# Opening of a diffusion mixer layer: tiles of x by groups of four, half of them normalised on GpSimd, weights stored by partition

### Which function is being tuned?

```python
mod = silu(c) @ w_mod + b_mod;  shift, scale, gate = split(mod, 3)
h = layernorm(x) * (1 + scale) + shift
qa, ka, va, za, qr, kr, vr, zr = split(h @ w_in)
# (A) differential attention, 8 heads; latent tokens use rotary and also read cached keys and values
oa = (softmax(q1 k1^T / 8) - lam * softmax(q2 k2^T / 8)) v
oa = (rmsnorm(oa) * subln_g * (1 - lam_init) * silu(za)) @ w_pa
# (B) retention over chunks of 128, forward and backward
orr = (layernorm(of + ob) * ret_gn_g * silu(zr)) @ w_pr
ga, gr = split(sigmoid(h @ w_gate + b_gate))
y = layernorm(alpha * x + gate * ((ga * oa + gr * orr) @ w_out)) * ln_g + ln_b
```

### Which lines change?

- x goes by groups of four tiles ("quads"), latent first: quads 1, 2, 3, 4 before attention and the context quad 0 within head 0's attention, as "x" units of four transposes whose results VectorE scales.
- The first eight x tiles are asked for at the start, together with the modulation weights; the next six once the modulation matmuls are done, into the memory of modulation weights; the last six once the second quad is transposed.
- PSUM blocks are 128x512 (four tiles) instead of 128x256, given to ScalarE or VectorE by a table. GpSimd normalises 8 of the 20 tiles, and takes roots for two tiles at a time.
- Ten units of head 0 come before attention instead of seven; the cached keys are taken last instead of first in each group of steps.
- Nothing in the opening waits any more for the loads of nine small constants of the decays, and the row load for the gates comes later.
- All weights but w_out are stored so that each partition's part of a load is one run of memory.

```diff
@@ -68,12 +68,12 @@
...
-    d.wmod = din("w_mod", [D, 3 * D])
+    d.wmod = din("w_mod", [6, 128, 8, 512])
...
-    d.wa = din("wa", [8, D, WA_COLS])
-    d.wr = din("wr", [8, D, WR_COLS])
-    d.wg = din("wg", [8, D, 512])
+    d.wa = din("wa", [8, 128, 8, WA_COLS])
+    d.wr = din("wr", [8, 128, 8, WR_COLS])
+    d.wg = din("wg", [8, 128, 8, 512])
...
@@ -191,14 +195,14 @@
 
 
     st = Arena(nc, at_E, p2.cur)
-    t.XT = [st.alloc(f"XT{i}", [128, D]) for i in range(3)]
     sx = Arena(nc, at_QD, at_QD + 12 * KB)
-    t.XT += [sx.alloc(f"XT{i}", [128, D]) for i in range(3, 6)]
     sg = Arena(nc, at_gate, at_gate + 8 * KB)
-    t.XT += [sg.alloc(f"XT{i}", [128, D]) for i in range(6, 8)]
+    t.XT = [(sg if i in (3, 7) else st if i > 3 else sx).alloc(f"XT{i}", [128, D]) for i in range(NX)]
     sw = Arena(nc, at_oagT, at_oagT + 24 * KB)
     t.wm = [sw.alloc(f"wm{i}", [128, 8, 512], BF16) for i in range(3)]
     t.wm.append(Arena(nc, TOP - 8 * KB, TOP).alloc("wm3", [128, 8, 512], BF16))
+    sw = Arena(nc, at_oagT, at_oagT + 24 * KB)
+    t.XT += [sw.alloc(f"XT{i}", [128, D]) for i in range(NX, 14)] + t.XT[4:6] + t.XT[0:4]
...
+QUADS = (1, 2, 3, 4, 0)
+BLOCK_ENGINE = ("ADADAAAA", "AAAAAAAA", "AADAADDA", "AAADDADA")
+START_UNITS = (("v", 1), ("qr", 1), ("kr", 1), ("z", 1), ("kr", 2), ("v", 2), ("qr", 2), ("kr", 3), ("v", 3), ("kr", 4))
+POOL_NORMS = (0, 3, 5, 6, 9, 11, 13, 14)
...
 def sp_start(nc, d, t, s):
     sp = nc.sync
...
     sp.dma_start(out=t.ident, in_=d.ident).then_inc(s.id_ld, 16)
     for g in range(20):
-        if g == 2:
-            sp.wait_ge(s.wm_ld0, 16)
-        if g == 4:
-            sp.wait_ge(s.wm_ld2, 16)
+        if g == 8:
             sp.dma_start(out=t.ropeC[:, 0:1024], in_=d.ropeC[:, 0:1024]).then_inc(s.rope_ld0, 16)
             sp.dma_start(out=t.ropeS[:, 0:1024], in_=d.ropeS[:, 0:1024]).then_inc(s.rope_ld0, 16)
-        if g == 12:
+            sp.wait_ge(s.mod_mm, 1)
+        if g == 14:
             sp.dma_start(out=t.ropeC[:, 1024:2048], in_=d.ropeC[:, 1024:2048]).then_inc(s.rope_ld1, 16)
             sp.dma_start(out=t.ropeS[:, 1024:2048], in_=d.ropeS[:, 1024:2048]).then_inc(s.rope_ld1, 16)
-        if g >= NX:
-            sp.wait_ge(s.x_tr, 4 * ((g - NX) // 2 + 1))
-        sp.dma_start(out=t.XT[g % NX], in_=d.xs[g * 128:(g + 1) * 128, :]).then_inc(ld[g % NX], 16)
-    sp.wait_ge(s.x_tr, 40)
+            sp.wait_ge(s.x_tr, 16)
+        row = QUADS[g // 4] * 512 + g % 4 * 128
+        sp.dma_start(out=t.XT[g], in_=d.xs[row:row + 128, :]).then_inc(x_ld(s, g), 16)
+    sp.wait_ge(s.u_pe, U2[0, "x", 7] + 1)
     sp.dma_start(out=t.gate_bc, in_=d.bgrow).then_inc(s.row_ld, 16)
 
 
...
 def pool_start(nc, d, t, s):
...
-    wv = d.wmod.rearrange("(kt p) c -> p kt c", p=128)
     wm_ld = (s.wm_ld0, s.wm_ld1, s.wm_ld2, s.wm_ld3)
     for blk in range(4):
-        pool.dma_start(out=t.wm[blk], in_=wv[:, :, blk * 512:(blk + 1) * 512]).then_inc(wm_ld[blk], 16)
+        pool.dma_start(out=t.wm[blk], in_=d.wmod[blk]).then_inc(wm_ld[blk], 16)
...
-    for g in range(4):
-        root(g)
+    root(nc, t, s, 0)
+    pool_norm(nc, t, s, 0)
+    root(nc, t, s, 1)
+    pool_norm(nc, t, s, 3)
+    root(nc, t, s, 2)
+    pool_norm(nc, t, s, 5)
+    root(nc, t, s, 3)
+    pool_norm(nc, t, s, 6)
+    rope(nc, t, s, 0, "qr", 1)
+    root(nc, t, s, 4)
+    pool_norm(nc, t, s, 9)
+    root(nc, t, s, 5)
+    pool_norm(nc, t, s, 11)
+    rope(nc, t, s, 0, "kr", 1)
+    root(nc, t, s, 6)
+    pool_norm(nc, t, s, 13)
+    root(nc, t, s, 7)
+    pool_norm(nc, t, s, 14)
...
-    for p in range(10):
-        for g in (2 * p + 4, 2 * p + 5):
-            if g < 20:
-                root(g)
-        if p == 5:
-            load_wa(nc, d, t, s, 1)
-        for kind, a in units_behind(p):
-            if kind in ("qr", "kr"):
-                rope(nc, t, s, 0, kind, a)
+    root(nc, t, s, 8)
+    rope(nc, t, s, 0, "kr", 2)
+    rope(nc, t, s, 0, "qr", 2)
+    rope(nc, t, s, 0, "kr", 3)
+    root(nc, t, s, 9)
+    rope(nc, t, s, 0, "kr", 4)
+    load_wa(nc, d, t, s, 1)
...
+def root(nc, t, s, p):
+    pool = nc.gpsimd
+    u = p % (NX // 2)
+    pool.wait_ge(s.ln_stat, 6 * p + 6)
+    if p >= NX // 2:
...
+def pool_norm(nc, t, s, g):
+    u = g % NX
+    nc.gpsimd.wait_ge(s.ln_rs, 4 * (g // 2) + 4)
+    nc.gpsimd.tensor_scalar(out=t.XT[g], in0=t.XT[g], scalar1=t.rsl[u], scalar2=t.nbl[u], op0=ALU.mult,
+                            op1=ALU.add).then_inc(s.xn_p, 1)
...
+def act_blocks(nc, t, s, q):
+    act = nc.scalar
+    for kt in range(8):
+        if BLOCK_ENGINE[q][kt] == "A":
+            act.wait_ge(s.x_tr, 8 * q + kt + 1)
+            act.activation(out=hcols(t, kt, QUADS[q] * 512, 512), in_=t.PS[:, (8 * q + kt) % 6, :], func=AF.Identity,
+                           scale=t.scale1T[:, kt, 1:2], bias=t.shiftT[:, kt, 1:2]).then_inc(s.hT_a, 1)
...
+        act.dma_start(out=o, in_=i).then_inc(s.dec_ld, 16)
+    norm(nc, t, s, 1)
+    norm(nc, t, s, 2)
...
-                silu_tanh(nc, t, s, 0, a)
+    act_blocks(nc, t, s, 0)
+    norm(nc, t, s, 4)
+    norm(nc, t, s, 7)
+    act_blocks(nc, t, s, 1)
+    norm(nc, t, s, 8)
+    silu_tanh(nc, t, s, 0, 1)
+    norm(nc, t, s, 10)
+    act_blocks(nc, t, s, 2)
+    norm(nc, t, s, 12)
+    norm(nc, t, s, 15)
+    act_blocks(nc, t, s, 3)
+    norm(nc, t, s, 16)
+    norm(nc, t, s, 17)
...
 def pe_start(nc, d, t, s):
...
+    def block(q, kt, pair):
+        n = 8 * q + kt
+        if n >= 6 and pair == 0:
+            wait_block(pe, s, (n - 6) // 8, (n - 6) % 8)
+        for i in (2 * pair, 2 * pair + 1):
+            ins = pe.transpose(t.PS[:, n % 6, i * 128:(i + 1) * 128], t.XT[4 * q + i][:, kt * 128:(kt + 1) * 128], t.ident)
+        if pair:
+            ins.then_inc(s.x_tr, 1)
+    def pairs(q, pair):
+        wait_norms(pe, s, 4 * q + 2 * pair + 1)
+        for kt in range(6):
+            block(q, kt, pair)
+    def blocks(q):
+        for pair in range(2):
+            pairs(q, pair)
+    def rest(q):
+        for kt in (6, 7):
+            block(q, kt, 0)
+            block(q, kt, 1)
...
@@ -549,19 +660,28 @@
...
-        if j in (7, 11):
-            turn(1, j // 4 - 1)
     ins.then_inc(s.mod_mm, 1)
-    for k in (2, 3):
-        turn(1, k)
-    for p in range(2, 10):
-        for k in range(4):
-            turn(p, k)
-        for kind, a in units_behind(p):
-            pe.wait_ge(s.hT_a, len(ACT_BLOCKS) * 2 * (a + 1))
-            pe.wait_ge(s.hT_d, len(DVE_BLOCKS) * 2 * (a + 1))
-            for x in range(PARTS):
-                unit_part(nc, t, s, 0, kind, a, x)
+    blocks(0)
+    rest(0)
+    pe.wait_ge(s.wa_ld0, 16)
+    unit("v", 1)
+    unit("qr", 1)
+    pairs(1, 0)
+    unit("kr", 1)
+    pairs(1, 1)
+    rest(1)
+    unit("z", 1)
+    pairs(2, 0)
+    unit("kr", 2)
+    unit("v", 2)
+    pairs(2, 1)
+    rest(2)
+    unit("qr", 2)
+    blocks(3)
+    rest(3)
+    unit("kr", 3)
+    unit("v", 3)
+    unit("kr", 4)
 
 
...
-FIRST_UNITS = ((), (("kr", 1), ("qr", 1), ("v", 1)), (("kr", 2), ("v", 2)), (("kr", 3),), (("kr", 4),))
-HEAD_UNITS = AHEAD_UNITS + OWN_UNITS
+FIRST_OWN = (("z", 2), ("v", 4)) + tuple(("x", kt) for kt in range(8)) + (("k", 0), ("q", 0), ("v", 0), ("z", 0))
...
+NORM_AT = {1: 18, 2: 19}
...
-        todo = [("own", h) + x for x in own]
+        todo = [("own", h) + x for x in (own if h else first)]
...
-    if kp == 0:
+    if kp == 8:
         return t.ckT[:, h, j * 128:(j + 1) * 128], t.cvb[:, j, h, 0:129]
-    c = 4 + (kp - 1) * 2 + j
+    c = 4 + kp * 2 + j
     return t.kT[i][:, c * 128:(c + 1) * 128], t.vS[i][:, c, 0:129]
...
-    if kind == "v":
+        if (h, kind, a) == (0, "x", 0):
+            wait_norms(pe, s, 19)
+        if h == 0 and kind != "x" and a == 0:
+            pe.wait_ge(s.u_dve, U2[0, "x", 7] + 1)
+    if kind == "x":
+        for i4 in (2 * x, 2 * x + 1):
+            ins = pe.transpose(PS[:, b, i4 * 128:(i4 + 1) * 128], t.XT[16 + i4][:, a * 128:(a + 1) * 128], t.ident)
+    elif kind == "v":
...
+    if kind == "x":
+        dve.tensor_scalar(out=t.hTa[:, a, 0:512], in0=PS[:, b, :], scalar1=t.scale1T[:, a, 0:1], scalar2=t.shiftT[:, a, 0:1],
+                          op0=ALU.mult, op1=ALU.add).then_inc(s.u_dve, 1)
+    elif kind == "q":
...
+        if gs in NORM_AT:
+            norm(nc, t, s, NORM_AT[gs])
...
     consts = _consts()
+    rows = lambda w: np.ascontiguousarray(w.reshape(-1, 8, 128, w.shape[-1]).transpose(0, 2, 1, 3))
```

More of the change, by code:

```diff
@@ L162, in alloc_tiles @@
     t.nbl = [nbl[:, i] for i in range(NX)]
+    t.mean2 = [mv[:, 2 * i:2 * i + 2, 0] for i in range(NX // 2)]
+    t.var2 = [mv[:, 2 * i:2 * i + 2, 1] for i in range(NX // 2)]
+    t.rsl2 = [rsl[:, 2 * i:2 * i + 2, 0] for i in range(NX // 2)]
+    t.nbl2 = [nbl[:, 2 * i:2 * i + 2, 0] for i in range(NX // 2)]
     p2a = Arena(nc, BIG + 64 * KB, BIG + 88 * KB)
@@ L288, in alloc_sems @@
     s.x_ld7 = sem("x_ld7")
+    s.x_ld8 = sem("x_ld8")
+    s.x_ld9 = sem("x_ld9")
+    s.x_ld10 = sem("x_ld10")
+    s.x_ld11 = sem("x_ld11")
```

(157 more changed lines are left out.)

75 lines of the change are left out of this document (31 added, 44 removed).

### Where does the old version spend its time?

The page is one execution under the profiler, slowest core; times in us unless marked ns, Lnnn a source line. Parts: engine busy times, 40 slices in busy tenths (PEclk is TensorE's granted clock), DMA queues, the critical chain, the costliest instruction groups (busy, mean ns, idle before and its releaser), DMA issues.

```text
span 1072.4 us, 26708 instructions; the slowest of 8 cores (1065.1 to 1072.4 us)
## 1 busy us (share of the span) xinstructions
PE 952.3 (89%) x9360; PEld 639.9 (60%) x9360; DVE 573.5 (53%) x1497; ACT 550.8 (51%) x830; POOL 363.8 (34%) x519
## 2 busy tenths in 40 slices
PE   1256898998989999898999989999999899999995
PEld 1245556666666666566666678888888444444462
DVE  1266447456564745656465446566665421225788
ACT  1188585765656566565656646666666511111110
POOL 2236224143331513423253012222222187622332
PEclk9999999999999999999999999999999899999998
DMA  9995130030300303030061402222254055789963
GB/s 171 209 281 104 60 52 10 12 51 2 60 2 24 39 12 50 2 60 3 22 80 15 68 2 36 36 36 37 36 75 125 6 93 104 112 180 154 171 188 140
DMA packets 58176, 78.25 MB, mean 73 GB/s; under 512 B 5568, under 2 KB 48320, under 8 KB 57792
## 3 DMA queue, kind: packets, MB, share of 16 engines
q0 software_dynamic: 42640, 38.80, 27.1%
q1 hardware_dynamic: 13536, 37.30, 10.3%
q10 hardware_dynamic: 1872, 0.44, 0.3%
HBM read 103.80 MB, written 11.53 MB: 108 GB/s over the span
## 4 chain that ended last, share of the span: by engine, by line
PE 69%; DVE 11%; DMA 7%; issue 7%; ACT 3%; POOL 1%; DVEq 0%; SPq 0%; ACTq 0%; POOLq 0%
PE PS L1549 14%; PE PS L855 12%; PE PS L1234 11%; PE PS L789 10%; PE PS L834 6%; PE PS L786 4%; PE PS L1257 4%; DMA s_wm<-w_mod 3%; PE PS L1595 3%; DMA s_XT<-xs 3%; DVE s_on L1082 2%; DMA s_WG<-wg 1%; DVE s_rs L1023 1%; ACT s_onr L1364 1%; DVE s_r L1024 1%
## 5 line engine op out<-in xcount | busy, mean ns | idle before, releaser
L912 ACT ACTIVATE s_E<-PS 128x1024 bf16<-128x1024 f32 x304 | 298.5, 1021 | 177.8 <-PE PS L834 169.4
L855 PE MATMUL PS<-s_vS,s_E 128*128 128x129 bf16 x2176 | 171.1, 221 | 3.9 <-DVE s_oa L1053 3.9
L855 PEld LDWEIGHTS PS<-s_vS,s_E 128*128 128x128 bf16 x2176 | 133.9, 98 | 56.9 <-issue 36.7
L789 PE MATMUL PS<-s_hTa,s_WA 128*128 128x512 bf16 x576 | 153.3, 378 | 0.5 <-ACT s_hTa L512 0.5
L1135 POOL TENSOR_TENSOR s_ss<-s_ss,s_eps 128x2 f32<-128x2 f32 x48 | 10.0, 209 | 260.4 <-DVE s_o L1057 260.4
L1549 PE MATMUL PS<-s_hTa,s_WG 128*128 128x512 bf16 (+1 forms) x416 | 92.0, 376 | 5.1 <-DVE s_innT L1425 2.9
L834 PE MATMUL PS<-s_qT,s_kT 64*128 64x256 bf16 x1088 | 87.4, 272 | 3.9 <-ACT s_E L912 3.9
L1234 PE MATMUL PS<-s_WR,s_hTa 128*128 128x256 bf16 x768 | 89.9, 273 | 1.1 <-DVEq L374 1.1
L1561 ACT ACTIVATE s_ta<-PS,s_bgTh 128x512 f32<-128x512 f32 (+1 forms) x26 | 17.0, 654 | 139.4 <-PE PS L1549 135.3
L1234 PEld LDWEIGHTS PS<-s_WR,s_hTa 128*128 128x128 bf16 x768 | 73.7, 98 | 9.0 <-issue 1.2
L1105 POOL TENSOR_TENSOR s_rs<-s_rs,s_ropeS 128x512 f32<-128x512 f32 x48 | 60.8, 1267 | 35.8 <-DVE s_rs L1023 35.8
(11 more groups left out here) (182 smaller groups left out, 1744.6 us busy)
## 6 DMA issues: line engine op xcount, KB each, us to landing
s_WG<-wg POOLq DMA_DIRECT2D x16, 1024.0 KB, 11.0
s_XT<-xs SPq DMA_DIRECT2D x20, 512.0 KB, 12.9
s_WA<-wa POOLq DMA_DIRECT2D x8, 1024.0 KB, 12.1
...
```

The lines of the kernel that those rows point to most:

```text
L789: ins = pe.matmul(PS[:, b, :], lhsT=W[:, x, c0:c0 + 128], rhs=hcols(t, x, a * 512, 512), start=(x == 0), stop=(x == 7))
L855: ins = pe.matmul(PS[:, 4 + qt, m * 256:m * 256 + 129], lhsT=E[:, m, j, qt * 128:(qt + 1) * 128], rhs=vap, start=(kp == 0 and j == 0 and m ...
L912: act.activation(out=t.E[gs % 3], in_=PS[:, b:b + 2, :].rearrange("p m (j q) -> p m j q", j=2), func=AF.Exp, scale=0.125).then_inc(s.ex, 1)
```

### How long did it take before?

| what | value |
|---|---|
| median of 3 runs | 1073.92 us (1072.19 to 1212.42) |
| profiled execution | 1073.47 us; span of its slowest core 1072.4 us, of the others 1065.1 to 1070.2 us |
| PE, VectorE, ScalarE, GpSimd busy, whole span | 89%, 53%, 51%, 34% |
| PE busy in 0 to 60 us | 12.02 us |
| PE busy in 60 to 120 us | 42.82 us |
| ScalarE, one normalisation of 128x1024 | 1244 ns, 20 of them |
| GpSimd, one tensor_tensor of 128x512 in a rotary | 1278 ns |
| landing of one modulation block, median | 31.7 us |

### What did the forecast say?

The prediction took PE as the bound almost everywhere, but mostly transfers in the opening. Modulation to 49 us, then 48 and 4 us, put scores 10 us earlier; less 1.4 and perhaps 1 us in attention: 1065 us, range 1052 to 1075 us.

### Did it help?

New time over old: 0.9884, so faster.

The changed kernel takes 1061.7 us (median of 6 runs) beside 1075.5 us; the ratio is 0.9884, 95% interval [0.9871, 0.9897]: 12.5 us less. In some executions of either kernel the cores of one die run at a lower clock and the time is longer; medians here take these slow runs in, while ratios and the 12.5 us compare fast runs alone. The profiled span of the slowest core is 1061.1 us, against 1072.4 us.

The account below looks back on a forecast made before the run.

Parts of the forecast that it names:

- 10 us won in the opening: Before the first score matmul: scores start near 101 us instead of 111.36 us, 10 us earlier.
- End of the modulation: In the opening: about 48 us of transfers plus some 3 us of start, estimated at 49 us; before, 47.00 us.
- a few us: In the modulation's weight loads: the gain taken for the layout by partition, which makes longer runs of memory.
- 48 us of transfers and 3 us of start: Before the modulation ends: 4.2 MB of weights (32 us) beside x tiles and rope tables (5.2 MB, 16 us), plus start.
- Because eight tiles are already normalised: After the modulation: with six more tiles asked for at once, the two 14 us waits for x nearly go.
- From the modulation to the scores: In the opening: 48 us of transposes and units in PE's queue, against 64 us before, plus 4 us added.
- The 128 transposes: Between modulation and scores: 32 groups of four on PE, at 3.65 us for 16 transposes, 29 us.
- The ten units: Between modulation and scores: ten units on PE at 1.95 us each, 19 us.
- Waits: Between modulation and scores: 4 us for late tiles 14 and 15 and GpSimd's serial roots, normalisations and ropes.
- Given back in attention: In attention: 1.4 us of added PE work and perhaps 1 us of waiting for two PSUM banks.
- The added PE work of 1.4 us: In attention: eight units of transposes come in (7.3 us) and three projection units go (5.9 us).
- The rival: GpSimd's normalisations delay roots and ropes some 15 us, new transposes stall in attention: 1080 us; no chance of its own given.

### Why was the prediction right in its outcome and wrong in several steps?

The prediction was 1065 us, with 10 us won in the opening (all that comes before the first scores of attention) and about 2.4 us given back in attention. Measured were 1061.7 us, 17 to 21 us won in the opening on the eight cores (18.7 us in the mean) and 7 to 10 us given back (9.0 us in the mean). The outcome lay in the range by luck in part: two errors of opposite sign nearly cancelled.

**The main cause.** The opening had two bounds, one behind the other, and the change moves both.
- The first is what the transfer engines bring, and in which order. With the old weight layout put back into the changed kernel it took 1071.8 us instead of 1061.7, and attention began 9.0 us later; with the cached keys and values loaded early again, 1066.8 us and 5.2 us later; with shift and scale made to wait for nine small constants, 1075.1 us and 13.2 us later.
- The second is the old order: pairs of tiles, and all 20 tiles ahead of attention, where the change has groups of four and 16 tiles. With the transfer parts alone (layout, late cache loads, split constants) in the kernel before, it took 1069.6 us, ratio 0.9949, and attention began at 109.8 us, against 110.3 us in the kernel before and 91.6 us in the changed one. With the modulation ahead of the transposes as well it took 1071.1 us, and attention began at 110.1 us. So in the old order nothing of the transfer parts reaches the scores; the 5 us that they won in time were won behind attention.

Which part of the new order lifts the second bound was not separated. With pairs, PE stood still for 23 to 27 us between the modulation and the scores, with the new order for 9.5 to 12 us. ScalarE's work before the scores fell from 52.7 to 28.8 us: 128x512 blocks in 784 ns instead of 128x256 in 572 ns, more blocks on VectorE, the context tiles left for attention, and eight normalisations on GpSimd. With these eight put back on ScalarE (38.0 us of work) attention began 2.5 us later and the kernel took 1064.3 us. With pairs and early modulation, the chain of waits from the last awaited load of x to the scores was 56 us on the slowest core, of which ScalarE had 8 and GpSimd, mostly with the roots of single tiles, 13 (15 and 10 on another core); the changed kernel takes roots for two tiles at a time. So ScalarE's load, GpSimd's roots and the number of hand-overs per tile remain as causes.

The effects don't add up to 12.5 us, as each of them is worth something only where the others hold.

**End of the modulation: predicted 49 us, measured 38.6 to 41.4 us** on the eight cores (start of its last matmuls). The term that was too small was the weight layout, "a few us". It was 11 us on the slowest core: with the old layout the last block came at 51.9 us instead of 40.9 us, and the rest of the sum, 48 us of transfers and 3 us of start, came close to the 51.9 us. The prediction had no source for the size. The cost per MB fell from 7.7 to 6.7 us, which for 4.2 MB of modulation weights is 4 us, an estimate. The larger part is that the weights get the engines' time ahead of x: x tiles took a median of 20.1 us to land instead of 10.6 us with the old layout.

**"Because eight tiles are already normalised".** This reason for a shorter way to the scores fell. When the last modulation matmuls started, at 41.35 us, VectorE was only taking up the fourth tile (its statistics started at 15.4, 25.2, 32.9 and 41.5 us), and the eighth followed at 54.6 us. With tiles 2 to 7 held back as before, the kernel took 1060.5 us, no slower, though attention began 2.2 us later in the mean. The transfer engines were busy all the time in either order (a share of 0.98 to 1.02 in 20 to 60 us), so asking earlier only changed who went first.

**The small constants.** The prediction didn't look at the split of one wait from 13 constants into 4 and 9. It is the part without which the new layout does harm: in the kernel before, layout and late cache loads without the split gave 1080.2 us, ratio 1.0051; with the split 1069.6 us. The last constant landed at 59.8 us there, against 24.5 us before.

**From the modulation to the scores: predicted 52 us, measured 51.6 us** on core 0 (41.35 to 92.99 us) and 49.5 to 53.0 us on the eight. The sum was right by luck, as its terms were not. The 128 transposes took 17.9 us and not 29: the prediction took 3.65 us for 16 from a group that started after PE had stood for 7.80 us, where the same trace has 16 in 1.91 us at 77.59 us:

```profile
77.59 1.91 PE L539 MATMUL PS<-s_ident,s_XT 128*128 128x128 f32 x16
```

The ten units took 23.8 us and not 19, as three of them took 3.3 to 3.5 us instead of 1.95, at a granted clock of 0.52 to 0.54. Waits were 10.8 us and not 4. By then another engine was near its limit: on core 7 VectorE was busy 9.1 of 10 us in 60 to 70 us and again in 70 to 80 us.

**Given back in attention: predicted 2.4 us, measured 7 to 10 us.** The added PE work of 1.4 us was counted. Missed was VectorE, which scales the transposed context tiles inside attention: PE stood 3.95 us before one such unit of transposes and 1.07 us before the first context unit, and the granted clock was 0.83 in 110 to 130 us on core 0. With the decay arithmetic 12 steps later the 3.95 us became 2.05 us, the clock stayed at 1.00, and attention was 2.3 to 6.7 us shorter on all eight cores (4.8 us in the mean), but the timed ratio, 0.9864 [0.9842, 0.9886], doesn't tell it from 0.9884. So the decay chains are about half of the loss by the trace, and whether moving them saves time stays open, as does the rest of the 7 to 10 us.

**The rival** of the prediction, GpSimd's normalisations delaying its roots and ropes by 15 us, did not come: one took 1.20 us there, about as long as the 1.24 us on ScalarE, and attention began 2.5 us earlier with them than without.
